# Dense gate and up products: high and low token parts stream together, 512 columns wide, through one load of each high weight block

## The edit

The two halves of the tokens' split, `hT_hi` and `hT_lo`, become two planes of one tensor `hT`. For each weight block of gate and up, one matmul with the high weight block streams both planes (512 columns) into a whole bank: the first half gets high by high, the second high weight by low tokens. A second matmul with the low weight block streams the high plane (256 columns) into the first half. Gate takes banks 0 and 1, up banks 2 and 3, in every chunk. Afterwards ScalarE copies the second half of a bank into `d_g` or `d_u`, VectorE adds the first half, the silu reads `d_g`, and the product reads `d_u`.

```diff
-        hT_hi = sb("hT_hi", [P, KT, T], F32R)
-        hT_lo = sb("hT_lo", [P, KT, T], F32R)
+        hT = sb("hT", [P, 2, KT, T], F32R)
+        hT_hi, hT_lo = hT[:, 0], hT[:, 1]
...
+        d_g = sb("d_g", [P, 2, T])
+        d_u = sb("d_u", [P, 2, T])
...  ScalarE
+                        if kind == "G":
+                            act.wait_ge(piece_used, dense_done("G", c))
+                            for f in range(2):
+                                A(d_g[:, f, :], bank[f][:, T:2 * T], ACT.Copy).then_inc(g_copied, 1)
                         if kind == "U":
                             act.wait_ge(piece_used, dense_done("U", c))
                             for f in range(2):
+                                if c >= 1:
+                                    act.wait_ge(prod_done, 2 * (c - 1) + f + 1)
+                                A(d_u[:, f, :], bank[2 + f][:, T:2 * T], ACT.Copy).then_inc(u_copied, 1)
+                            for f in range(2):
+                                act.wait_ge(g_summed, 2 * c + f + 1)
                                 if c >= 2:
                                     act.wait_ge(prod_done, 2 * (c - 2) + f + 1)
-                                A(d_sg[:, c % 2, f, :], bank[(c % 2) * 2 + f][:, 0:T], ACT.Silu).then_inc(sg_done, 1)
+                                A(d_sg[:, c % 2, f, :], d_g[:, f, :], ACT.Silu).then_inc(sg_done, 1)
...  VectorE
+                        if kind == "G":
+                            for f in range(2):
+                                dve.wait_ge(g_copied, 2 * c + f + 1)
+                                V.tensor_tensor(d_g[:, f, :], bank[f][:, 0:T], d_g[:, f, :], ALU.add
+                                                ).then_inc(g_summed, 1)
                         if kind == "U":
                             for f in range(2):
+                                dve.wait_ge(u_copied, 2 * c + f + 1)
+                                V.tensor_tensor(d_u[:, f, :], bank[2 + f][:, 0:T], d_u[:, f, :], ALU.add
+                                                ).then_inc(u_summed, 1)
+                            for f in range(2):
+                                dve.wait_ge(u_summed, 2 * c + f + 1)
                                 dve.wait_ge(sg_done, 2 * c + f + 1)
...
-                                V.tensor_tensor(d_prod[:, c % 2, f, :], bank[(c % 2) * 2 + f][:, T:2 * T],
+                                V.tensor_tensor(d_prod[:, c % 2, f, :], d_u[:, f, :],
                                                 d_sg[:, c % 2, f, :], ALU.mult).then_inc(prod_done, 1)
...  TensorE
-                            if kind == "G" and c >= 2:
-                                pe.wait_ge(prod_done, 2 * (c - 1))
+                            if c >= 1:
+                                pe.wait_ge(g_summed if kind == "G" else u_summed, 2 * c)
                             for f in range(2):
-                                o = bank[(c % 2) * 2 + f][:, 0:T] if kind == "G" else bank[(c % 2) * 2 + f][:, T:2 * T]
+                                o = bank[f if kind == "G" else 2 + f]
+                                fc = slice(f * P, (f + 1) * P)
                                 for k in range(KT):
                                     if j == 0 and f == 0:
                                         pe.wait_ge(hTlo_done, KT + max(k + 1, 2))
-                                    r = mm3(o, wh[:, k, f * P:(f + 1) * P], wl[:, k, f * P:(f + 1) * P],
-                                            hT_hi[:, k, :], hT_lo[:, k, :], k == 0, k == KT - 1)
+                                    if j <= 1 and k == 0 and 2 * j + f > 0:
+                                        pe.wait_ge(hTlo_done, 2 * KT)
+                                    M(o[:], wh[:, k, fc], hT[:, :, k, :], start=k == 0, stop=False)
+                                    r = M(o[:, 0:T], wl[:, k, fc], hT_hi[:, k, :], start=False, stop=k == KT - 1)
                             r.then_inc(piece_used, 1)
```

More of the change, by code:

```diff
@@ L401, in build @@
         sg_done = sem("sg_done")
+        g_copied = sem("g_copied")
+        u_copied = sem("u_copied")
+        g_summed = sem("g_summed")
+        u_summed = sem("u_summed")
         prod_done = sem("prod_done")
```

## What the kernel has to compute

```python
def swiglu(h, w_gate, w_up, w_down):
    return (jax.nn.silu(h @ w_gate) * (h @ w_up)) @ w_down

for l in range(DEPTH):                       # DEPTH = 2
    h = rms_norm(x, attn_norm[l])
    x = x + hybrid_mixer(h, l, ...)          # conv, latent attention, differential attention
    h = rms_norm(x, ffn_norm[l])
    if l % 2 == 0:
        x = x + swiglu(h, w_gate_dense[j], w_up_dense[j], w_down_dense[j])
    else:
        x = x + moe_ffn(h, w_router[j], w_gate_exp[j], w_up_exp[j], w_down_exp[j])
return rms_norm(x, final_norm)
```

## Baseline

| | |
|---|---|
| median of 3 runs | 1322.89 us |
| the profiled execution's own time | 1321.78 us |
| its span | 1320.0 us |
| granted TensorE clock, mean | 0.975 |
| busy: PE, DVE, ACT | 1260.0, 1011.0, 828.8 us |
| dense stage, first gate matmul to the adds of its result | 158.04 to 342.62 us |
| DMA in the stage, share of 16 engines | 0.57 (184 GB/s) |

### Its profile

How to read it: one execution, slowest core, us unless ns; L and a number is a source line. 1 busy time by engine, 2 the same in 40 slices (tenths; PEclk the granted TensorE clock), 3 DMA queues, 4 the chain that set the end, 5 groups by cost and what they waited for, 6 DMA issues and landing times.

```text
span 1320.0 us, 18637 instructions
## 1 busy us (share of the span) xinstructions
PE 1260.0 (95%) x6834; PEld 1070.5 (81%) x6834; DVE 1011.0 (77%) x1083; ACT 828.8 (63%) x877; POOL 117.7 (9%) x121
## 2 busy tenths in 40 slices
PE   6898899999899888999999999999999999999997
PEld 6776799999787676888888888888888888888885
DVE  5886654455579747888888888888888887887985
ACT  5356444433544745777777777777777777777774
POOL 2860000000069001000000000000000000000000
PEclk9899999999899797999999999999999999999998
DMA  9400665555442039999999999999999999999950
GB/s 327 147 20 1 206 215 190 182 179 184 123 156 76 17 120 361 377 361 327 356 366 328 351 364 332 347 367 329 348 365 329 350 364 329 348 363 332 349 216 32
DMA packets 174725, 344.40 MB, mean 261 GB/s; under 512 B 5558, under 2 KB 63476, under 8 KB 174676
## 3 DMA queue, kind: packets, MB, share of 16 engines
q1 hardware_dynamic: 173852, 341.27, 73.4%
q0 software_dynamic: 624, 1.93, 0.4%
q10 hardware_dynamic: 200, 0.54, 0.1%
HBM read 342.67 MB, written 1.05 MB: 260 GB/s over the span
## 4 chain that ended last, share of the span: by engine, by line
PE 87%; DVE 7%; ACT 3%; issue 2%; DMA 0%; SPq 0%; POOL 0%; POOLq 0%; DVEq 0%; ACTq 0%
PE bank L1432 26%; PE bank L1434 26%; PE bank L1433 26%; PE bank L1714 3%; PE bank L1734 1%; DVE cv L1086 1%; PE bank L1529 1%; DVE lo_ring L965 1%; DVE xn L1086 1%; ACT hi_ring L658 1%; PE bank L1569 1%; PE bank L1726 1%; PE bank L1727 1%; PE bank L1511 0%; DMA vec_rows<-in_diff_subln 0%
## 5 line engine op out<-in xcount | busy, mean ns | idle before, releaser
L970 DVE TENSOR_TENSOR lo_ring<-raw_m,hi_ring 128x2048 fp32r<-128x2048 f32 x168 | 382.6, 2288 | 51.2 <-ACT hi_ring L664 51.1
L664 ACT ACTIVATE hi_ring<-raw_m 128x2048 fp32r<-128x2048 f32 x168 | 322.2, 1919 | 84.6 <-PE bank L1434 84.6
L1432 PE MATMUL bank<-hi_ring,hT_hi 128*128 128x512 f32 (+2 forms) x896 | 336.3, 375 | 0.0
L1434 PE MATMUL bank<-hi_ring,hT_lo 128*128 128x512 f32 (+2 forms) x896 | 329.6, 368 | 0.0
L1433 PE MATMUL bank<-lo_ring,hT_hi 128*128 128x512 f32 (+2 forms) x896 | 329.0, 367 | 0.0
L970 DVE TENSOR_TENSOR lo_ring<-raw_a,hi_ring 128x2048 fp32r<-128x2048 f32 x96 | 219.3, 2291 | 41.0 <-ACT hi_ring L664 41.0
L664 ACT ACTIVATE hi_ring<-raw_a 128x2048 fp32r<-128x2048 f32 x96 | 183.4, 1918 | 57.5 <-PE bank L1434 57.5
L965 DVE TENSOR_TENSOR lo_ring<-raw_a,hi_ring 128x2048 fp32r<-128x2048 f32 (+2 forms) x59 | 131.8, 2236 | 96.3 <-ACT hi_ring L658 96.3
L1432 PEld LDWEIGHTS bank<-hi_ring,hT_hi 128*128 128x128 f32 x896 | 169.6, 189 | 30.6 <-DVE lo_ring L970 2.4
L1434 PEld LDWEIGHTS bank<-hi_ring,hT_lo 128*128 128x128 f32 x896 | 169.4, 189 | 28.7
L1433 PEld LDWEIGHTS bank<-lo_ring,hT_hi 128*128 128x128 f32 x896 | 169.7, 189 | 27.4 <-issue 0.5
(11 more groups left out here) (266 smaller groups left out, 1421.9 us busy)
## 6 DMA issues: line engine op xcount, KB each, us to landing
raw_m<-in_w_down_exp SPq DMA_DIRECT2D x80, 1024.0 KB, 5.4
raw_a<-in_w_up_exp SPq DMA_DIRECT2D x48, 1024.0 KB, 5.7
raw_m<-in_w_gate_exp SPq DMA_DIRECT2D x48, 1024.0 KB, 5.6
raw_a<-in_w_gate_exp SPq DMA_DIRECT2D x40, 1024.0 KB, 5.7
raw_m<-in_w_up_exp SPq DMA_DIRECT2D x40, 1024.0 KB, 5.9
raw_a<-in_w_in SPq DMA_DIRECT2D x12, 1024.0 KB, 7.0
raw_a<-in_w_gate_dense SPq DMA_DIRECT2D x11, 1024.0 KB, 5.4
raw_a<-in_w_up_dense SPq DMA_DIRECT2D x11, 1024.0 KB, 5.5
```

Source lines behind the costliest of these rows:

```text
L664: A(hi_of(NA + j), t, ACT.Copy).then_inc(hi_ready, 1)
L970: V.tensor_tensor(lo_of(NA + j), expert_slot(i, j)[0], hi_of(NA + j).bitcast(F32), ALU.subtract).then_inc(lo_ready, 1)
L1432: M(o, lh, rh, start=start, stop=False)
L1434: return M(o, ll, rh, start=False, stop=stop)
```

## Expected

The prediction took TensorE's matmul steps to bound the dense stage: 352 blocks at about 0.010 us less take 3.5 us off the path, added copies and adds cost nothing there, giving 1319.5 us, range 1316.5 to 1322.5.

## Timing with the edit

The kernel needs nearly the same time, 0.31% less.

In seven runs each, taking turns on one chip, the kernel before took 1321.55 us (1321.30 to 1323.42) and the changed one 1317.98 us (1315.54 to 1319.63): a ratio of 0.9969, 95% interval 0.9957 to 0.9980. A second comparison, 16 runs of the kernel before and 11 of the changed one, gave 1321.26 and 1318.73 us, ratio 0.9978, interval 0.9969 to 0.9987. The forecast was 1319.5 us, range 1316.5 to 1322.5.

A forecast was written before the change was run, and what follows sets the result against it.

The forecast's parts named there:

- The size per block: Dense gate and up: a weight block costs 0.348 us instead of 0.358, about 0.010 us saved, columns staying 768.
- TensorE alone bounds the stage: Dense stage, 170 to 340 us: TensorE is busy throughout, so the stage is as long as its matmuls' starts are apart.
- The weight loads that vanish were hidden and bring nothing: Dense gate and up: the weight loads no longer needed were hidden, so dropping them gains nothing of its own.
- term of 3.5 us: Dense gate and up: 22 pieces of 16 blocks, 352 blocks, take 3.5 us off the path.
- Copies and adds lie off the path: Dense stage: four copies and four adds per chunk, some 1.6 us more on either engine, on engines half idle.
- The chain from the up piece to the split product: End of the last up piece: grows by about 0.8 us, and the down piece that needs it doesn't wait.
- The total: Whole kernel: 1319.5 us; chance 0.57 of faster by over 0.2%, 0.35 within 0.2%, 0.08 slower.
- The strongest way to be slower: Dense stage: wide matmul no faster than two of 256, late weight splits cost 0.4 us per chunk, about 1327 us; slower 0.08.

## Looking back

### Why the prediction was right, and which of its numbers were off

The forecast was that TensorE's own steps bound the stage, that a block of 768 columns costs less in two matmuls than in three, and that the added copies and adds lie off the path. These steps held. The size per block and what was said of the weight loads did not.

**The main cause** of the gain is that each of the 352 weight blocks of the dense gate and up takes two pairs of weight load and matmul instead of three, with the same 768 columns streamed. A block went from 0.360 to 0.353 us, a chunk of 32 blocks from 17.01 to 16.79 us, and the dense stage from 184.58 to 182.19 us. With the wide matmul alone cut into two of 256 columns again, and everything else of the change kept, every chunk took 17.01 us and the kernel 1321.85 us, 1.0001 times the kernel before (interval 0.9991 to 1.0010).

**TensorE alone bounds the stage: right.** It waited for nothing and was busy for all 170.00 us from 170 to 340 before and for all 166.00 us from 170 to 336 after, at a granted clock of 1.00, that is at the 2.4 GHz level. The saving in its steps is the saving of the stage.

**The size per block: forecast 0.010 us, measured 0.007 us in the first profile.** The forecast took 0.119 us for a matmul of 256 columns, where 48 of them in a row gave 0.120, and 0.229 us for one of 512 columns, read in the down piece. Both readings are a little low for this pattern: 0.358 against 0.360 us before, 0.348 against 0.353 us after. So the term of 3.5 us came out as 2.4 us. The miss after the change sits in the wide matmul: in the gate and up pieces it stepped at 0.236 us on average where 0.229 were forecast, the narrow one at 0.117 us. It is no fixed number, though. In a second profile of the same changed kernel every other chunk took 16.61 us, with 0.347 us a block, the forecast size; in these chunks the wide matmul stepped at 0.230 us and the narrow one still at 0.117.

The stage of that second profile took 338.16 - 158.65 = 179.51 us, 2.68 us less than in the first. Half of this is the clock: from 156 to 162 us it was granted at 1.00, in the first at 0.72, and with 1.00 there and every chunk at 16.78 to 16.80 us the kernel with neighbouring blocks in different banks took 180.85 us for the stage (180.83 us with the copies and adds left out, at the same chunks and clock). So like compares with like as follows: at 0.72, 184.58 us before and 182.19 us changed, 2.4 us less; at 1.00, 183.27 us with the wide matmul cut in two and 180.85 us with it whole, 2.4 us less; at 1.00 with the short chunks, 179.51 us, 3.8 us less.

Three causes were tried for the 5 ns between 0.348 and 0.353 us a block, and none of them alone is it, since chunks of 16.78 us and more came without each: with the copies and adds left out the chunks took 16.78 to 16.79 us, with neighbouring blocks in different banks 16.78 to 16.80 us, and with the two planes side by side 16.60 and 16.78 us by turns, as in the second profile of the unaltered change. What switches between 0.353 and 0.347 us stays open.

**Copies and adds lie off the path: right.** VectorE's share in the stage rose from 0.50 to 0.59 and ScalarE's from 0.42 to 0.50, which is 1.6 and 1.4 us a chunk (forecast 1.6). The chain from the up piece to the split product grew by 0.7 us (forecast 0.8), and TensorE waited for none of it. With them left out the kernel took 0.9974 times the kernel before (0.9965 to 0.9983), against 0.9969 and 0.9978 with them, at chunks of 16.78 to 16.79 us.

**"The weight loads that vanish were hidden and bring nothing": not shown, and open to doubt.** Narrow matmuls show a shortest step. In the kernel before, the 192-column matmuls of the input projection start 0.112 us apart at a granted clock of 1.00. By the columns they would take 0.082 us, an estimate from the steps here: 256 columns more cost 0.229 - 0.120 = 0.109 us, 0.43 ns a column.

```profile
74.23 0.27 PE L1432 MATMUL bank<-hi_ring,hT_hi 128*128 128x192 f32 x1
74.34 0.28 PE L1433 MATMUL bank<-lo_ring,hT_hi 128*128 128x192 f32 x1
74.46 0.27 PE L1434 MATMUL bank<-hi_ring,hT_lo 128*128 128x192 f32 x1
74.57 0.27 PE L1432 MATMUL bank<-hi_ring,hT_hi 128*128 128x192 f32 x1
```

Also in the kernel before, 32 matmuls of 128 columns in a row, from 604.77 us on, start 0.113 us apart, and four transposes of 128 columns from 530.21 us on 0.108 us apart. With a block cut into four matmuls of 256, 128, 128 and 256 columns it took 0.463 us, 0.116 us for each load, and the kernel 1356.64 us. Pairs of a full 128 x 128 load and a matmul thus follow each other at 0.108 to 0.116 us at best, and the 0.120 us of 256 columns lies just above that. A 512-column matmul is well clear of it.

The kernel before also shows what a shorter load does to a 256-column matmul. In its first input projection 24 of them in a row have a weight block of 96 columns instead of 128, with a recorded load of 0.16 instead of 0.19 us. The first of them, and the first one behind them that has 128 again:

```profile
36.83 0.28 PE L1432 MATMUL bank<-hT_hi,hi_ring 128*96 128x256 f32 x1
39.65 0.28 PE L1432 MATMUL bank<-hT_hi,hi_ring 128*128 128x256 f32 x1
```

They step at (39.65 - 36.83) / 24 = 0.1175 us, against 0.120 us with 128. Most of the step stays, so it isn't the load that makes most of it. But the 2.5 ns that go are of the size in question: three such steps make 0.3525 us, just the 0.353 us of a block in the changed kernel, and there the narrow matmul too steps at 0.117 us, with a full load but next to a wide one. So the whole gain of 7 ns may be what full loads cost when one comes every 256 columns. The forecast put the gain down to the matmul and nothing to its load. Neither is proved: load and matmul vanish together here, and the 0.347 us of the short chunks lie below three such steps.

The Trainium skill, in "TensorE: Matmul & The Clock Gate", section "LDWEIGHTS (loading the stationary operand)", puts a load at its columns over 1.2 in ns; for 128 columns that makes 107 ns, an estimate. The measured 0.108 to 0.116 us lies 1 to 9 ns above. The same page's section "Back-to-back issue gap" lists 262 cycles for 256 columns and 518 for 512 as the gap of isolated matmuls, which makes 109 and 216 ns at 2.4 GHz; the steps here were 0.120 and 0.229 us, so for this kernel the measurement decides.

**The total: a forecast gain of 3.4 us, measured 3.6 and 2.5 us, is partly luck.** Of the 3.2 us between the first two spans the stage gave 2.39 us; 0.31 us were lost ahead of it, and 1.0 us was gained in the mixers of layer 1 (156.5 to 155.5 us), where the change has no part. There the granted clock fell at other moments, and the changed kernel alone took 155.5 us for that stretch in its first profile and 495.9 - 338.2 = 157.7 us in its second. The stretch from the end of the stage to the router logits (window; length, PE busy, clock, DMA share, GB/s) in the kernel before, in the changed one, and in the second profile of the changed one:

```profile
342.60:499.10 156.50, 137.18 (x826) 0.92 0.32 103
```
```profile
340.50:496.00 155.50, 136.45 (x826) 0.93 0.32 104
```
```profile
338.20:495.90 157.70, 138.92 (x826) 0.91 0.31 103
```

The matmuls are the same 826 each time, and the length goes with the clock: 0.93, 0.92 and 0.91 gave 155.5, 156.5 and 157.7 us. At the start of the stage it is the same. From 156 to 162 us, where TensorE comes out of the short waits of the norm's transposes, the granted clock was 0.72 (partly the 1.2 GHz level) in the profile of the kernel before and in the first of the changed one, and 1.00 in the second. It was 1.00 too with the wide matmul cut in two, whose stage took 183.27 us instead of the 184.58 before, with the same chunks of 17.01 us: 1.3 us for the clock. Of 35 runs of the kernel before, the twelve with a mean clock of 0.976 or more took 1318.87 to 1320.72 us and the others 1320.51 to 1323.95 us. Against that scatter the repeated comparison gave 0.9978 (0.9969 to 0.9987). The 0.9982 that 2.4 us of 1321.3 make lies inside that interval, and so does the 0.9971 of 3.8 us, so it does not tell how often the short chunks came. The absolute forecast of 1319.5 us also set out from a median of three runs, 1322.89 us, that was 1.3 us above the median of seven.

**The strongest way to be slower did not occur.** It was that the wide matmul over two planes steps no faster than two of 256 columns and that later weight splits make TensorE wait in every chunk. From 170 us to the end of the last up piece TensorE waited for nothing, and the wide matmul stepped at 0.230 to 0.236 us where two of 256 take 0.240.

### What to carry to other kernels

When TensorE has no gaps, columns are not the only price. At equal columns, three load and matmul pairs of 256 cost 0.360 us and a pair of 512 with one of 256 cost 0.347 to 0.353 us, while cutting one matmul of 256 into two of 128 columns cost 0.463 - 0.360 = 0.103 us, nearly a full step of 0.116 us for the pair added. So merging streams that share a stationary block paid 7 to 13 ns for a pair of 256 columns here, and by that cut it would pay some 0.1 us for a pair of 128, an estimate. The extra copies and adds were free here, where their engines are idle about half the time; what they cost on busier engines no run shows. A gain of 0.2% needs repeated comparisons and a marker inside the stage, such as the distance between like instructions of neighbouring chunks, since a clock that falls elsewhere moves the total by as much. It also needs more than one trace of the same kernel: the marker itself moved here, from 16.79 to 16.61 us.

### What had not been expected of the hardware

- One and the same kernel stepped its chunks at 16.79 us in one profile and at 16.61 and 16.78 us by turns in another, at a granted clock of 1.00 in both. The one profile of the kernel before and the one of the kernel with three matmuls a block have 17.01 us in every chunk, to within 0.01 us.
- A 128-column matmul behind a full weight load is hardly cheaper than one of 192 or 256: 0.108 us (transposes), 0.113 us, and 0.116 us for each pair of the cut block, against 0.112 and 0.120 us.
- A weight load shorter by a quarter, 96 columns instead of 128, changes the step of a 256-column matmul from 0.120 to 0.1175 us.
- The granted clock from 156 to 162 us, behind the norm, was 0.72 in one profile of the changed kernel and 1.00 in another, and this is worth 1.3 us of the dense stage (184.58 against 183.27 us at chunks of 17.01 us, 182.19 against 180.85 us at 16.79 us).
